# Step and decay columns of a DeltaNet projection: weights of 12 columns padded to 32, four chunks in the column tiles

## The edit

The tile of step and decay weights gets 32 columns for each chunk, the last 20 of them zeros. The product of chunk c goes to the 32 output partitions of column tile c % 4, so that four partial sums lie in one PSUM bank at partitions 0, 32, 64 and 96; the loops over chunks and halves change places. VectorE copies all 128 partitions. A 128x12 matrix `quarters`, the sum of the identity's four blocks of 32 columns, adds the four partial sums in the product that replaces the transpose of 12 rows. The weights' load now writes into every 32 columns' first 12.

```diff
--- before.py
+++ after.py
@@ -178,7 +178,9 @@
         stats = sb("stats", P, 5 * NT)
         rstd, rstd_in, sqsum, sqone, sqtwo = (stats[:, i * NT:(i + 1) * NT] for i in range(5))
         vstage = (sqsum, sqone)
-        wba = sb("wba", P, KD, 2 * DN_H)
+        wba4 = sb("wba", P, KD, 32)
+        wba = wba4[:, :, 0:2 * DN_H]
+        quarters = sb("quarters", P, 2 * DN_H)
         tok = sb("tok", P, 9, NCH + 1, DN_H)
         small = sb("small", P, 52)
         memx = sb("memx", P, N_MEM)
@@ -258,7 +260,7 @@
         mem_k_in, mem_v_in = ([sem(f"mem_{x}_in{g}") for g in range(2)] for x in "kv")
         hid = sem("hid")
         ba_done, ba_out = sem("ba_done"), sem("ba_out")
-        ba_rows = rstd[0:2 * DN_H, :]
+        ba_rows = rstd[:, :]
         half_done, half_out = sem("half_done"), sem("half_out")
         n_stored = [0]
 
@@ -1073,10 +1075,12 @@
             pe.wait_ge(loaded, LOADS)
             pe.wait_ge(tk_dve, 1)
             pe.wait_ge(rstd_ready, stat["mix_pre0"])
-            for c in range(KD):
-                for b in range(2):
-                    last = nc.tensor.matmul(PB[0:2 * DN_H, 4 + b, 0:HALF], wba[:, c, :], hT[:, c, PART[b]],
-                                            start=c == 0, stop=c == KD - 1)
+            pe.wait_ge(zeroed, 1)
+            for b in range(2):
+                for c in range(KD):
+                    g = c % 4
+                    last = nc.tensor.matmul(PB[32 * g:32 * g + 32, 4 + b, 0:HALF], wba4[:, c, :], hT[:, c, PART[b]],
+                                            start=c < 4, stop=c >= 4)
             last.then_inc(ba_done, 1)
 
         def pe_turn_tokens(pe):
@@ -1084,7 +1088,7 @@
             pe.wait_ge(ba_out, 1)
             for t in range(NCH + 1):
                 m = min(P, NT - t * P)
-                nc.tensor.transpose(baP[0:m, t, :], ba_rows[:, t * P:t * P + m], ident[0:2 * DN_H, 0:2 * DN_H])
+                nc.tensor.matmul(baP[0:m, t, :], ba_rows[:, t * P:t * P + m], quarters[:, :], start=True, stop=True)
                 last = nc.tensor.transpose(rcP[t][0:m, :], rstd_in[:, t * P:t * P + m], ident)
             last.then_inc(tk_pe, 1)
 
@@ -1092,7 +1096,7 @@
 
             dve.wait_ge(ba_done, 1)
             for b in range(2):
-                last = nc.vector.tensor_copy(ba_rows[:, PART[b]], PB[0:2 * DN_H, 4 + b, 0:HALF])
+                last = nc.vector.tensor_copy(ba_rows[:, PART[b]], PB[:, 4 + b, 0:HALF])
             last.then_inc(ba_out, 1)
 
         def pe_sums(pe):
@@ -2497,7 +2501,8 @@
                 if c < 2:
                     dve_lo(dve, "in_a", 0, c)
             dve.wait_ge(loaded, LOADS)
-            nc.vector.tensor_tensor(wba[:, :, :], wba[:, :, :],
+            nc.vector.tensor_reduce(quarters[:, :], ident.rearrange("p (g x) -> p x g", g=4)[:, 0:2 * DN_H, :], AX_X, ALU.add)
+            nc.vector.tensor_tensor(wba, wba,
                                     gains[:, GAINS.index("mix_pre0"), :].unsqueeze(2).to_broadcast([P, KD, 2 * DN_H]),
                                     ALU.mult).then_inc(tk_dve, 1)
             dve_conv(dve)
@@ -2541,6 +2546,7 @@
             nc.gpsimd.memset(qblk[:, :, :, :], 0.0)
             nc.gpsimd.memset(epsc, EPS)
             nc.gpsimd.memset(qepsc, P * EPS)
+            nc.gpsimd.memset(wba4[:, :, 2 * DN_H:], 0.0)
             nc.gpsimd.memset(onec, 1.0).then_inc(zeroed, 1)
             nc.gpsimd.memset(rawp[:, :, 0:DN_TAPS - 1], 0.0).then_inc(pads_zeroed, 1)
             pool.sem_inc(tail_kept, 2)
@@ -2606,7 +2612,7 @@
                     unit_of("in_a", 1, 1)
             load(loaded, dnw[:, :, :], d["dn_w"])
             load(loaded, cstate[:, 0:QKV * DEC_B * (DN_TAPS - 1)], d["dn_state"])
-            load(loaded, wba[:, :, :], d["w_ba"])
+            load(loaded, wba, d["w_ba"])
             load(loaded, alog, d["a_log"].to_broadcast([P, DN_H]))
             load(loaded, dtb, d["dt_bias"].to_broadcast([P, DN_H]))
             load(loaded, ogain, d["o_gain"])
```

## The program it belongs to

```python
def run_trunk(x, ...):                                  # layer 0 of two, the DeltaNet layer
    xn = rms_norm(h, norm_mix_pre[l])                   # h: 512 prompt + 64 sample tokens, 1024 wide
    proj = xn @ w_in_a[l]
    dn_out, c_new, s_new = deltanet_mixer(proj[..., :A_DN_COLS], ...)
    mem_out = memory_attend(proj[..., A_DN_COLS:], mem_k[l], mem_v[l])
    ...

def deltanet_mixer(proj, conv_state, s0, conv_w, a_log, dt_bias, o_gain):
    qkv, conv_new = causal_conv(proj[..., :DN_QKV], conv_state, conv_w)
    qkv = jax.nn.silu(qkv)
    ...
    z = proj[..., DN_QKV:DN_QKV + DN_WIDTH]
    b_in = proj[..., DN_QKV + DN_WIDTH:DN_QKV + DN_WIDTH + DN_HEADS]   # 6 columns: step
    a_in = proj[..., DN_QKV + DN_WIDTH + DN_HEADS:A_DN_COLS]           # 6 columns: decay
    beta = jax.nn.sigmoid(b_in)
    g = -jnp.exp(a_log) * jax.nn.softplus(a_in + dt_bias)
    o, s_new = gated_delta_rule(q, k, v, beta, g, s0)
    ...
```

## The kernel as it stood

| what | value |
|---|---|
| median of 3 runs | 1849.74 us (1847.99 to 1849.89) |
| span of the profiled execution | 1844.9 us |
| TensorE products, weight loads | 1730.1 us (94%), 1607.7 us (87%) |
| VectorE, ScalarE, GpSimd | 1013.3 us (55%), 712.2 us (39%), 388.7 us (21%) |
| granted TensorE clock, mean over the span | 0.972 |

### Its profile

The page is one execution under the profiler, slowest core; times in us unless marked ns, Lnnn a source line. Parts: engine busy times, 40 slices in busy tenths (PEclk is TensorE's granted clock), DMA queues, the critical chain, the costliest instruction groups (busy, mean ns, idle before and its releaser), DMA issues. The chain is left out here.

```text
span 1844.9 us, 36986 instructions
## 1 busy us (share of the span) xinstructions
PE 1730.1 (94%) x14094; PEld 1607.7 (87%) x14094; DVE 1013.3 (55%) x1850; ACT 712.2 (39%) x1239; POOL 388.7 (21%) x581
## 2 busy tenths in 40 slices
PE   8999888879799999999999999799899999999997
PEld 6999677768598999999998998465598999999997
DVE  4672455560527676767225433567537767668224
ACT  4332333321546333336225312455536333336222
POOL 1553344432001222221000000343300222221000
PEclk9999999987899999999999999899999999999999
DMA  5222211100522222222222224899721222222222
GB/s 172 70 90 80 72 36 36 36 21 1 194 80 69 80 80 80 87 83 97 91 91 69 80 69 183 271 312 321 246 82 58 80 80 80 88 82 80 89 91 86
DMA packets 78377, 188.68 MB, mean 102 GB/s; under 512 B 9442, under 2 KB 25186, under 8 KB 77906
## 3 DMA queue, kind: packets, MB, share of 16 engines
q1 hardware_dynamic: 71618, 168.38, 27.3%
q0 software_dynamic: 6672, 19.10, 3.1%
HBM read 175.90 MB, written 11.55 MB: 102 GB/s over the span
## 5 line engine op out<-in xcount | busy, mean ns | idle before, releaser
L702 PE MATMUL PB<-parts,wparts 128*128 128x288 f32 x8664 | 1169.2, 297 | 21.6 <-DVE wparts L671 10.5
L702 PEld LDWEIGHTS PB<-parts,wparts 128*128 128x128 f32 x8664 | 1163.4, 190 | 26.0 <-DVE wparts L671 20.8
L661 ACT ACTIVATE wparts<-ring 128x1024 fp32r<-128x1024 f32 x198 | 209.9, 1060 | 682.7 <-PE PB L702 681.9
L671 DVE TENSOR_TENSOR wparts<-ring,wparts 128x1024 fp32r<-128x1024 f32 x174 | 212.9, 1225 | 272.3 <-ACT wparts L661 262.8
L1061 POOL COPY cnew<-arena 128x2 f32 (+1 forms) x106 | 115.0, 1085 | 343.9 <-DVE arena L986 341.1
L998 DVE SCALAR_TENSOR_TENSOR arena<-arena,ffw 128x512 f32<-128x512 f32 x176 | 133.8, 760 | 19.3 <-DVE arena L999 12.5
L983 DVE TENSOR_TENSOR arena<-PB,stats 128x288 f32<-128x288 f32 x88 | 40.3, 458 | 127.9 <-PE PB L702 121.3
L712 PE MATMUL PB<-parts,wparts 128*128 128x288 f32 x648 | 104.7, 310 | 3.9 <-DVE parts L541 3.3
L712 PEld LDWEIGHTS PB<-parts,wparts 128*128 128x128 f32 x648 | 90.9, 188 | 12.9 <-DVE parts L541 7.3
L1256 PE MATMUL PB<-arena 64*64 64x64 f32 x1500 | 61.3, 234 | 18.2 <-DVE arena L1483 14.6
L1256 PEld LDWEIGHTS PB<-arena 64*64 64x64 f32 x1500 | 56.6, 148 | 22.9 <-issue 9.7
(11 more groups left out here) (303 smaller groups left out, 1957.8 us busy)
## 6 DMA issues: line engine op xcount, KB each, us to landing
ring<-in_w SPq DMA_DIRECT2D x198, 512.0 KB, 3.4
arena<-in_kpages SPq DMA_DIRECT2D x64, 256.0 KB, 5.8
arena<-in_vpages SPq DMA_DIRECT2D x64, 256.0 KB, 5.4
arena<-in_kpages POOLq DMA_DIRECT2D x64, 128.0 KB, 2.7
arena<-in_vpages POOLq DMA_DIRECT2D x64, 128.0 KB, 4.9
membuf<-in_w SPq DMA_DIRECT2D x8, 512.0 KB, 5.7
arena<-in_state_dn SPq DMA_DIRECT2D x6, 512.0 KB, 5.2
o_dns_s<-arena SPq DMA_DIRECT2D x6, 512.0 KB, 3.9
```

Source lines behind the costliest of these rows:

```text
L661: nc.scalar.activation(wparts[:, 0, k, :], ring[:, k, :], ACT.Copy).then_inc(hi_ready, 1)
L671: nc.vector.tensor_tensor(wparts[:, 1, k, :], ring[:, k, :], wparts[:, 0, k, :].bitcast(F32), ALU.subtract).then_inc(lo_ready, 1)
L702: last = nc.tensor.matmul(dst(b), wparts[:, part, k, block * P:(block + 1) * P], x[:, row_, b * HALF:(b + 1) * HALF], start=start and part ...
```

## Expected

TensorE was taken to bound the projection stage; its 4.9 us lead would slow the convolution loop to 14.5 us a pair, losing about 9.5 us, carried to the end: 1859 us, range 1847 to 1863, slower 0.70.

## On the chip

Change in run time: +0.65%.

The changed kernel is slower: 1858.5 us (median of 9 runs, 1854.32 to 1862.70) against 1846.6 us for the kernel before, run again beside it (1834.83 to 1849.89). The ratio is 1.0065, with a 95% interval of 1.0044 to 1.0086, so the change costs 8 to 16 us. The span of the profiled execution is 1856.8 us, before 1844.9 us. One run of the kernel before, beside the first three experiments, took 1953.0 us at a granted clock of 0.83 and is in no ratio.

The account below looks back on a forecast made before the run.

Parts of the forecast that it names:

- Shorter products: Step and decay products on TensorE: about 2.1 us instead of 7.9 us, as 32-column products run four abreast elsewhere.
- Lead of TensorE: At the next weight unit, which waits for its low part from GpSimd, TensorE gains some 4.9 us.
- VectorE stands still while GpSimd subtracts: Convolution loop: a VectorE step beside GpSimd's weight split lasted 2.76 us, ending 0.55 us behind it; unhindered 0.75 us.
- Time of a pair: Convolution loop: a pair of units slows from 12.80 to about 14.5 us; TensorE waits for low parts in every pair.
- Products that turn rows to tokens: Five full-depth products that turn rows to tokens: TensorE loses 0.4 us again.
- Sum: Eight pairs end at 162.4 instead of 150.4 us; unit 20's low part comes late: about 9.5 us lost, carried to the end.
- The other side: Convolution loop: VectorE keeps 12.8 us a pair, 4.9 less 0.4 us stay, giving 1845.2 us; chance of faster 0.22.

Follow-up runs that it names:

- the first three experiments: Changed kernel with unit 2 held back: 1.0013; changed kernel with second subtraction held back: 0.9946; kernel before with 4 of 16 step and decay products: 1.0082.

## Review

### Why the prediction was right, and which term missed

The main cause of the loss is a wait on the far side of TensorE: with the step and decay products shortened, TensorE comes to the following units 5 us early, GpSimd's second subtraction of each pair of units (the low part of the second unit's weights) moves into VectorE's convolution steps, and the convolution loop of VectorE, ScalarE and GpSimd, which TensorE then waits for, slows from 12.80 to 14.42 us a pair. With TensorE's unit 2 held back until VectorE had finished the convolution of unit 0, and all of the change kept, the ratio to the kernel before was 1.0013. With the lead kept and only that subtraction held back until the pair's first unit was convolved, it was 0.9946. The kernel before with 12 of its 16 step and decay products left out, which gives the same lead without the change, came to 1.0082.

- **Shorter products.** Forecast: about 2.1 us instead of 7.9 us, by the rate of other 32-column products in the kernel. Measured: 2.15 us, a factor of 3.7. The Trainium skill, page "TensorEngine Tiling (Array Packing)", section "Theoretical Speedup", gives up to 4 times for a dimension of at most 32; the trace agrees with its 3.7.
- **Lead of TensorE.** Forecast: 4.9 us, since unit 2 must wait for its low part. Measured: 4.99 us, with a wait of 0.72 us for that low part.
- **VectorE stands still while GpSimd subtracts.** Forecast from one step of 2.76 us in the first pair. Measured: 2.8 us in each pair after the change, ending 0.55 us behind the subtraction's end; 0.75 us for the same step where the subtraction was held back. VectorE's PSUM reads, with their second input in SBUF, keep their 0.45 and 0.38 us beside a subtraction. The Trainium skill, page "SBUF — State Buffer", section "Who interferes with whom", says that a VectorE instruction with two SBUF inputs contends with a GpSimd instruction that reads SBUF, for a port pair that is an exclusive lock, and that one with at most one SBUF input, outside the 2-port perf modes, does not contend; these durations agree on both counts.
- **Time of a pair.** Forecast: 14.5 us. Measured: 14.42 us, as much as 12.80 us and the 1.62 us by which the step beside the second subtraction became longer (2.82 us instead of 1.20 us), and TensorE waits of about 1.35 us in each pair; ten waits, with the first of 0.72 us, make 13.2 us.
- **Products that turn rows to tokens.** This term missed, and in sign: forecast was a loss of 0.4 us for the five full-depth products. The stretch of them and of the five transposes between them shrank from 1.87 us (169.51 to 171.38) to 1.51 us (176.72 to 178.23), a gain of 0.36 us; the other two kernels with the change also take 1.51 us. No row stands behind the 0.4 us, and the forecast's sum left it out, though these products come behind the loop.
- **Sum.** Forecast: a loss of about 9.5 us at the end of the loop, carried to the end. Measured: unit 20 starts about 9.2 us later behind unit 0's first read (133.17 us, where the kernel before takes 123.98 us by an estimate from the 128.25 us of its 20 units), and with the 0.36 us gained in the turn the loss is 8.86 us up to the first product of the delta rule. The times give 12 us (8 to 16). The lost time is carried on: no later stage gives it back, as the part behind took 1640.5 us against 1635.3 us.
- **Luck in the time.** That the forecast of 1859 us came within 0.5 us of the measured 1858.5 us is luck, as two differences cancel: beside the changed kernel the kernel before ran 3.1 us faster than in the runs the forecast started from (1846.6 and 1849.74 us), and the loss was 2.4 us larger than forecast.
- **The other side.** The forecast gave 1845.2 us if VectorE kept its 12.8 us a pair. The changed kernel with that subtraction held back is that case: its stretch is 5.5 us shorter than before the change, near the 4.99 us of lead plus 0.36 us in the turn. So the change is worth its 5 us, once the loop behind it is kept in step.

Open: from that first product of the delta rule to the end, the profile after shows 5.2 us more than the one before. Part of it is TensorE's clock at the start of the delta rule, where four products took 2.71 us instead of 1.53 us. The mean granted clock was 0.90 of full speed in the 35 us around it, against 0.95 before, though TensorE had waited 2.56 us ahead of it in both. Another part is in the first layer's down-projection, where 876 records took 118.45 us instead of 115.72 us. The profiles do not tie these differences to the change. In three profiled kernels the code from that product on is that of the kernel before: the kernel before itself, the one with 12 products left out, and the kernel before with only the subtraction held back. There that part took 1635.3, 1642.6 and 1638.6 us, the four products 1.53, 2.90 and 1.53 us, and the 876 records 115.72, 117.05 and 118.56 us. Each kernel has only one profiled execution, so what sets these times stays open. Open too is why unit 0 is reached about 2 us earlier in the kernels with the change.

### What to carry to other kernels

Where two loops run at nearly the same pace (12.83 us of TensorE's products here, 12.80 us of the others' work), a gain in one can slow the other by moving an operation to another place in its period; look for what the faster engine releases, and what runs on the engine beside it at that time. An operation of GpSimd that reads SBUF can be tied by a semaphore to a stretch in which VectorE reads PSUM, rather than left to start as soon as its input is there: here that turned a ratio of 1.0065 into 0.9946, while in the kernel before, where the operation already lay there, it brought nothing (1.0021). An irregular first round of a loop, like the 13.64 us pair in the profile before (from its first PSUM read to the end of its last step), can show ahead of time what the loop will do in another phase.

### What the runs showed of the hardware

- The blocking goes both ways: GpSimd's copy of three elements takes 0.65 us when it meets a running convolution step of VectorE (here the one from 61.53 to 63.52 us), and 0.19 us when it doesn't. The timeline of the kernel after:

```profile
62.91 0.65 POOL L1063 COPY cnew<-arena 128x3 f32 x1
...
68.93 0.19 POOL L1063 COPY cnew<-arena 128x3 f32 x1 [2.80 <-DVE arena L1028]
```

- A wait placed on TensorE cost more than itself. In the changed kernel with TensorE's unit 2 held back until VectorE had finished unit 0, TensorE was idle for 6.07 us; the mean granted clock behind it, up to 60 us, was 0.93 of full speed, so that some of that stretch ran at the lower level of 1.2 GHz, and the 960 records of units 2 to 21 took 129.57 us. In the kernel before, without that idle time, the mean granted clock was 1.00 from 41.3 to 60 us, and the same records took 128.25 us. The line of that stretch (length, then busy time and count of TensorE's products, its weight loads, VectorE, ScalarE and GpSimd, then the granted clock, the DMA share and GB/s):

```profile
39.60:60.00 20.40, 20.39 (x143) 20.40 (x144) 12.49 (x25) 6.76 (x11) 7.32 (x11) 0.93 0.18 55
```
